# Depthwise convolution of a streaming encoder step: taps moved from TensorE to VectorE, weight blocks built on GpSimd, state copies on ScalarE

## The chip, the cores and the metric

The kernel runs on one core of a Trainium2 chip. The metric is device time in microseconds (us), the median of several runs of one launch. An execution under the hardware profiler gives the trace; its times count from the start of the profiled span.

## What is computed

One inference step of a two-layer encoder on 256 prompt tokens and 8 streams of 16 tokens, so 384 tokens of width 1024. Layer 0 mixes tokens with a Conformer convolution module, layer 1 with forgetting attention; every layer has a SwiGLU feed-forward block before and after its mixer. Only the convolution module matters here:

```python
def _conv_module(h, prev, pw1_w, pw1_b, dw_w, dw_b, cln_g, cln_b, pw2_w, pw2_b):
    u = h @ pw1_w + pw1_b
    u = u[..., :D_MODEL] * jax.nn.sigmoid(u[..., D_MODEL:])
    u_full = jnp.concatenate([prev.astype(u.dtype), u], axis=1)
    z = lax.conv_general_dilated(            # depthwise, 31 taps, causal
        u_full, dw_w.astype(u.dtype)[:, None, :], window_strides=(1,), padding='VALID',
        dimension_numbers=('NWC', 'WIO', 'NWC'), feature_group_count=D_MODEL) + dw_b
    z = jax.nn.silu(_layer_norm(z, cln_g, cln_b))
    return z @ pw2_w + pw2_b, u_full[:, -(CONV_K - 1):]
```

The second result, the last 30 gated rows of every stream, is the convolution state that is written out.

## The kernel before, in words

Activations stand feature-major: 128 channels on the partitions, 384 tokens along a row, eight such tiles d = 0 to 7. All matrix products run in three passes on split numbers (high and low parts). Weights come as units of 512 KB into a ring of four slots `raw`; ScalarE rounds each to `wH` and VectorE subtracts to get `wL` (`refill`, L816 and L1093). A TensorE unit of 24 matmuls waits for both.

The convolution stage is a loop over d, written out by hand on every engine, and each engine works strictly in the order of its own program.

- **TensorE** (L1736 to L1753): the first four units of `pw1` (tiles 0 and 1) come in `lead`. For d from 2 it computes unit A (values) and unit B (gates) of tile d, at d = 4 the matmul `shift(1)` between the two, some matmuls for a conditioning projection (`body_piece`), and then `taps(d - 3)`. `shift(1)` (L1618) takes the channel mean of the first finished tile, so it waits for z tile 0.
- **ScalarE** (L932 to L955): the copy of the shift into `cS` (at d = 4), a refill, the sigmoid of unit B (L939), a second refill, then eight DMA issues (L409) that shift the gated rows of tile d into the four-row layout that the TensorE taps read, then the square of tile d - 4 for the variance.
- **VectorE** (L1382 to L1404): waits for the sigmoid, makes the gated rows u (L1389, L1390), does two refills, and adds tile d - 3 together (`conv_out_tile`, L1379: TensorE's sum, the bias and VectorE's own taps, into z). Its own taps (`rest_taps`) stand ahead of the wait for the sigmoid.
- **GpSimd** (L742 to L756): residual scaling for the next layer norm (`residual(1)`, L723 and L725, 16 instructions), then centring of tile 0, running sums of z and of its square (L675, L684), and, after tile 4, the 16 copies of the convolution state (L752, L753).
- **SyncE** issues all other DMAs: weight units, conditioning pieces, the other eight row shifts of a tile, and the tap weights (`load_taps`).

Of the 31 taps 28 run on TensorE: seven groups of four taps, each with four blocks of 32 by 32 channels, for the prompt's 256 columns and the streams' 128, in all 56 matmuls a tile (`taps`, L1733). The diagonal blocks are built on the host, 448 KB a tile, and loaded into three places. The other three taps are VectorE's: per tap two instructions, which multiply a window of `uF` by a column and add to a running sum (`rstd` or `mS`). From tile 1 on the first of them subtracts `cS`.

The layer norm needs every tile's square and sum, so GpSimd's add chain and `conv_out_tile(7)` end the stage; then come the statistics on TensorE, conditioning products in the gap, and the projection `pw2`.

Of the kernel before, what the change touches and what calls it, by code (L numbers as in the profile page):

```python
# [17 lines left out]
ALU = mybir.AluOpType  # L18
ACT = mybir.ActivationFunctionType
AX = mybir.AxisListType  # L20

P = 128
# [10 lines left out]
HIST = CK - 1  # L33

QUADS = CK // 4
REST = CK - 4 * QUADS
UROW = HIST + SEQ + DB * (HIST + DS)
UW = UROW + 2
# [105 lines left out]
def build_program(nc, W, ADA0, ADA, par_d, con_d, x_d, c_d, conv_d, cw_d, kt_d, v_d, lf_d, wf_d,  # L145
                  y_o, kT_o, v_o, lf_o, conv_o, nc_d):
    with ExitStack() as ctx:
        place = [(nc.sbuf_base + 31) // 32 * 32]

        def at(name, shape, offset, dt=F32):  # L150
            return nc.alloc_sbuf_tensor_at(name, shape, dt, offset=offset)
# [7 lines left out]
        def sem(name):  # L159
            return ctx.enter_context(nc.semaphore(name))  # L160
# [15 lines left out]
        h32 = at("h32", [P, KT, T], hid + 3 * BLK)  # L176

        uF = at("uF", [P, KT, UW], hid)
        taps4 = at("taps4", [P, 2, QUADS + 1, P], hid + 4 * KT * UW)
        o4 = hid + 4 * KT * UW + 8 * (QUADS + 1) * P  # L180
# [5 lines left out]
        assert o4 + 56 * UW <= hid + 2 * FT * T * 4  # L186

        kvH = at("kvH", [P, KT, T], hid, F32R)
        kvL = at("kvL", [P, KT, T], hid + BLK, F32R)
# [69 lines left out]
        tapsT = at("tapsT", [P, QUADS, P], tmp.manual_sbuf_range[0])  # L259
# [51 lines left out]
        taps_in = [sem(f"taps_in{i}") for i in range(3)]  # L311
        u4_in = [sem(f"u4_in{i}") for i in range(4)]
        silu_done, rest_done = sem("silu_done"), sem("rest_done")
# [12 lines left out]
        y_done = sem("y_done")  # L326

        TAP_PLACE = ((0, 0), (1, 0), (0, 1), (1, 1), (0, 2), (2, 0), (0, 3), (1, 2))

        GATE_VEC = [V_L0 + 2, V_L0 + 5, V_L0 + 8, V_L1 + 2, V_L1 + 5, V_L1 + 8]

# [73 lines left out]
        def shifted_rows(queue, d, t):  # L406

            for g in range(4):
                queue.dma_start(shifted_tile(d, g)[32 * t:32 * t + 32, 0:UR], uF[32 * g:32 * g + 32, d, t:t + UR])\  # L409
                    .then_inc(u4_in[d % 4], 16)  # L410

        def tap_tile(d):

            s = TAP_PLACE[d][0]
            return tapsT[:] if s == 2 else taps4[:, s, 0:QUADS]

        def load_taps(queue, d):

            queue.dma_start(tap_tile(d), cw_d[d].rearrange("p (q c) -> p q c", q=QUADS))\
                .then_inc(taps_in[TAP_PLACE[d][0]], 16)  # L420

        block = ctx.enter_context(nc.Block())

# [2 lines left out]
        def _(sp):  # L426
# [105 lines left out]
            def conv_tile(d):  # L532

                sp.wait_ge(u_done, 2 + d + 1)
                if d > 3:
                    sp.wait_ge(cv_mm, d - 3)
                for t in range(2):
                    shifted_rows(sp, d, t)
                if 2 < d < KT - 1:
                    sp.wait_ge(cv_mm, d - 2)  # L540
                    load_taps(sp, d - 1 if d < KT - 2 else KT - 1)

            load_taps(sp, 0)
            load_taps(sp, 1)
            load_taps(sp, KT - 3)
            piece(B_CONV, 0)
            piece(B_CONV, 1)
            for i in range(4):
# [101 lines left out]
        def _(pool):  # L650
# [89 lines left out]
            op.then_inc(hist_ok, 1)  # L740
            pool.wait_ge(scaled_par, 2)
            residual(1)  # L742
            center(1, 0)
            for k in range(1, KT - 1):
                add_tile(1, k)
                add_square(1, k)
                if k == 4:
                    pool.wait_ge(u_done, 2 + KT)
                    pool.wait_ge(cv_mm, k + 1)
                    for d in range(KT):  # L750
                        to = conv_st[:, d] if d < KT - 1 else conv_end[:]
                        g.tensor_copy(to[:, 0:HIST], uF[:, d, SEQ:SEQ + HIST])  # L752
                        op = g.tensor_copy(  # L753
                            to[:, HIST:].rearrange("p (b t) -> p b t", b=DB),
                            uF[:, d, HIST + SEQ:UROW].rearrange("p (b t) -> p b t", b=DB)[:, :, DS:DS + HIST])
                    op.then_inc(hist_ok, 1)  # L756
            sums(2)
            modulate(2)
            residual(2)
# [49 lines left out]
        def _(act):  # L809
# [122 lines left out]
            for d in range(KT):  # L932
                j, n = d % 2, U_PW1 + 2 * d
                if d == 4:
                    shift(1)
                refill(n + RING, 2 * j)
                act.wait_ge(w_used, n + 2)
                act.wait_ge(u_done, d + 1)
                a.activation(sg[:, j, :], bank[2 * j + 1][:, 0:T], ACT.Sigmoid,  # L939
                             bias=pcol("pw1_b", KT + d)).then_inc(sig_done, 1)  # L940
                refill(n + RING + 1, 2 * j + 1)
                act.wait_ge(u_done, 2 + d + 1)
                if d > 3:
                    act.wait_ge(cv_mm, d - 3)
                shifted_rows(act, d, 2)
                if d == KT - 1:
                    act.wait_ge(cv_mm, KT - 3)
                    load_taps(act, KT - 2)
                shifted_rows(act, d, 3)
                if d > 3:  # L950
                    square(1, d - 4)
            square(1, KT - 4)
            square(1, KT - 3)
            square(1, KT - 2)
            square(1, KT - 1)  # L955
# [124 lines left out]
        def _(dve):  # L1080
# [270 lines left out]

            def rest_taps(d):

                total = (rstd, mS)[d % 2]
                acc = (total[:, 0:SEQ], total[:, SEQ:T].rearrange("p (b t) -> p b t", b=DB))
                shift = (cS[:, 0:SEQ], cS[:, SEQ:T].rearrange("p (b t) -> p b t", b=DB))
                if d > 0:
                    dve.wait_ge(cs_done, 2)
                if d > 1:
                    dve.wait_ge(z_ready, 2 + KT + d - 1)  # L1360
                for q in range(REST):
                    w = pcol("dw_rest", KT * q + d)
                    for part in range(2):
                        src = window(uF[:, d], 4 * QUADS + q)[part]
                        if q == 0 and d == 0:
                            op = v.tensor_scalar(acc[part], src, w, None, ALU.mult)
                        elif q == 0:
                            op = v.scalar_tensor_tensor(acc[part], src, w, shift[part], ALU.mult, ALU.subtract)
                        else:
                            dve.wait_ge(rest_done, 2 * REST * d + 2 * q + part - 1)  # L1370
                            op = v.scalar_tensor_tensor(acc[part], src, w, acc[part], ALU.mult, ALU.add)
                        op.then_inc(rest_done, 1)

            def conv_out_tile(d):

                dve.wait_ge(cv_mm, d + 1)
                dve.wait_ge(xa_done, KT + d + 1)
                dve.wait_ge(rest_done, 2 * REST * (d + 1))
                v.scalar_tensor_tensor(z[:, d, :], bank[4 + d % 2][:, 0:T], pcol("dw_b", d), (rstd, mS)[d % 2][:],  # L1379
                                       ALU.add, ALU.add).then_inc(z_ready, 1)  # L1380

            for d in range(KT):  # L1382
                j, n = d % 2, U_PW1 + 2 * d
                if d > 2:
                    rest_taps(d - 3)
                dve.wait_ge(sig_done, d + 1)
                A = bank[2 * j]
                uP, uS = window(uF[:, d], HIST)
                v.scalar_tensor_tensor(uP, A[:, 0:SEQ], pcol("pw1_b", d), sg[:, j, 0:SEQ], ALU.add, ALU.mult)  # L1389
                v.scalar_tensor_tensor(uS, A[:, SEQ:T].rearrange("p (b t) -> p b t", b=DB),  # L1390
                                       pcol("pw1_b", d), sg[:, j, SEQ:T].rearrange("p (b t) -> p b t", b=DB),
                                       ALU.add, ALU.mult).then_inc(u_done, 1)
# [12 lines left out]

# [127 lines left out]
        def _(pe):  # L1533
# [184 lines left out]
            def taps(d):  # L1718

                out = bank[4 + d % 2]  # L1720
                place, use = TAP_PLACE[d]
                weights = tap_tile(d)
# [260 lines left out]
def _tap_blocks(w):  # L1983

    taps = np.zeros((4 * QUADS, D), np.float32)
    taps[:] = w[:4 * QUADS]
    cw = np.zeros((KT, 4, 32, QUADS, 4, 32), np.float32)
    c = np.arange(32)
    cw[:, :, c, :, :, c] = taps.reshape(QUADS, 4, KT, 4, 32).transpose(4, 2, 1, 0, 3)
    return cw.reshape(KT, P, QUADS * P)  # L1990

def _constants():
# [78 lines left out]
```

## Time and profile before

| | us |
|---|---|
| median of 3 runs | 1589.62 |
| lowest and highest run | 1587.98 and 1590.3 |
| the profiled execution: its own time | 1591.82 |
| the profiled execution: its span | 1589.7 |
| TensorE busy | 1555.1 (98%) |
| VectorE busy | 793.6 (50%) |
| ScalarE busy | 598.6 (38%) |
| GpSimd busy | 284.9 (18%) |
| mean granted TensorE clock | 1.000 |

The span runs from the first to the last instruction of the profiled execution. Busy time tells how long an engine had an instruction in work; the chain of waits tells which work the end was waiting for. The convolution stage lies between 336 and 448 us.

### The profile page before, as it was taken

The numbers are of one execution on the slowest core, as the hardware profiler recorded it, in microseconds if no ns is written. First come the engines' busy times: TensorE is split into PE (matmuls) and PEld (weight loads), VectorE is DVE, ScalarE is ACT, GpSimd is POOL, SyncE is SP. The second block draws the span as 40 slices with busy tenths as digits, with TensorE's granted clock in tenths as the row PEclk, the third lists the DMA queues.
The fourth block names the chain that finished last, engine by engine and source line by source line (L and its number), as shares of the span: only waits on it lengthen the run. The fifth ranks groups of instructions, "written<-read, shape, count | busy, mean of one in ns | idle before, by whom it ended". The sixth has DMA issues, their size and how long they took to land.

```text
span 1589.7 us, 31088 instructions
## 1 busy us (share of the span) xinstructions
PE 1555.1 (98%) x12546; PEld 1492.9 (94%) x12546; DVE 793.6 (50%) x1250; ACT 598.6 (38%) x907; POOL 284.9 (18%) x317
## 2 busy tenths in 40 slices
PE   7999999999999999999999999999999999999998
PEld 6999999998789999999998999999997799999997
DVE  3443444475588434344663434344567684344443
ACT  3433333342155333333344333332346554333332
POOL 2200003250325000012340000012252051000121
PEclk9999999999999999999999999999999999999999
DMA  8645466579883555556417554566556724433441
GB/s 324 236 169 174 158 227 233 177 240 281 273 315 102 170 194 178 197 199 228 163 58 250 200 170 159 197 219 240 190 210 248 282 92 133 132 124 117 142 146 40
DMA packets 88717, 301.67 MB, mean 190 GB/s; under 512 B 10832, under 2 KB 16256, under 8 KB 87424
## 3 DMA queue, kind: packets, MB, share of 16 engines
q1 hardware_dynamic: 85408, 294.55, 54.1%
q10 hardware_dynamic: 3216, 5.80, 1.4%
q8 instruction: 68, 1.11, 0.3%
q14 instruction: 25, 0.20, 0.0%
HBM read 283.31 MB, written 6.32 MB: 182 GB/s over the span
## 4 chain that ended last, share of the span: by engine, by line
PE 90%; DVE 5%; ACT 2%; issue 1%; DMA 1%; POOL 0%; ACTq 0%; SPq 0%; DVEq 0%; POOLq 0%
PE bank L1546 72%; PE bank L1552 7%; PE bank L1572 4%; PE bank L1795 2%; PE bank L1733 1%; DVE wL L1093 1%; ACT wH L816 1%; PE bank L1888 1%; PE bank L1859 1%; DMA land<-ADA 0%; DVE z L1128 0%; PE bank L1830 0%; DVE z L1135 0%; DVE xa L1121 0%; DVE hL L1230 0%
## 5 line engine op out<-in xcount | busy, mean ns | idle before, releaser
L816 ACT ACTIVATE wH<-raw 128x1024 fp32r<-128x1024 f32 x324 | 341.8, 1059 | 506.4 <-PE bank L1546 469.0
L1546 PE MATMUL bank<-hH,wH 128*128 128x384 f32 x1496 | 503.0, 336 | 1.1 <-DVE wL L1093 1.0
L1546 PE MATMUL bank<-hH,wL 128*128 128x384 f32 x1496 | 500.0, 334 | 0.0
L1546 PE MATMUL bank<-hL,wH 128*128 128x384 f32 x1496 | 499.7, 334 | 0.0
L1093 DVE TENSOR_TENSOR wL<-raw,wH 128x1024 fp32r<-128x1024 f32 x324 | 405.5, 1277 | 178.4 <-ACT wH L816 175.7
L1546 PEld LDWEIGHTS bank<-hH,wH 128*128 128x128 f32 x1496 | 280.8, 188 | 5.8 <-DVE wL L1093 2.9
L1546 PEld LDWEIGHTS bank<-hL,wH 128*128 128x128 f32 x1496 | 280.9, 188 | 0.4
L1546 PEld LDWEIGHTS bank<-hH,wL 128*128 128x128 f32 x1496 | 280.8, 188 | 0.0
L1275 DVE TENSOR_TENSOR tmp<-sg,bank 128x384 f32<-128x384 f32 x88 | 48.7, 554 | 429.9 <-PE bank L1546 413.9
L1546 PE MATMUL bank<-hidH,wH 128*128 128x384 f32 x704 | 235.9, 335 | 0.0
L1546 PE MATMUL bank<-hidH,wL 128*128 128x384 f32 x704 | 235.3, 334 | 0.0
L1546 PE MATMUL bank<-hidL,wH 128*128 128x384 f32 x704 | 235.2, 334 | 0.0
L658 POOL TENSOR_TENSOR z<-z,cS 128x384 f32<-128x384 f32 x7 | 8.1, 1158 | 882.1 <-ACT cS L834 882.1
L892 ACT ACTIVATE sg<-bank 128x384 f32<-128x384 f32 x88 | 43.4, 493 | 252.1 <-PE bank L1546 234.5
L1546 PEld LDWEIGHTS bank<-hidH,wH 128*128 128x128 f32 x704 | 132.2, 188 | 1.2 <-issue 0.6
L1546 PEld LDWEIGHTS bank<-hidL,wH 128*128 128x128 f32 x704 | 132.2, 188 | 0.0
L1546 PEld LDWEIGHTS bank<-hidH,wL 128*128 128x128 f32 x704 | 132.2, 188 | 0.0
L1552 PE MATMUL bank<-hH,wH 128*128 128x384 f32 x232 | 79.5, 343 | 5.1 <-DVE hL L1230 3.9
L1552 PE MATMUL bank<-hL,wH 128*128 128x384 f32 x232 | 77.6, 334 | 1.1 <-issue 1.1
L1552 PE MATMUL bank<-hH,wL 128*128 128x384 f32 x232 | 77.7, 335 | 0.0
L684 POOL TENSOR_TENSOR sqs<-sqs,sqb 128x384 f32<-128x384 f32 x34 | 50.0, 1472 | 141.5 <-ACT sqb L846 141.5
L675 POOL TENSOR_TENSOR zs<-zs,z 128x384 f32<-128x384 f32 x31 | 47.0, 1515 | 46.3 <-DVE z L1264 46.3
(236 smaller groups left out, 1595.2 us busy)
## 6 DMA issues: line engine op xcount, KB each, us to landing
raw<-W SPq DMA_DIRECT2D x328, 512.0 KB, 3.8
araw<-ADA SPq DMA_DIRECT2D x52, 512.0 KB, 5.4
gapZ<-ADA SPq DMA_DIRECT2D x36, 512.0 KB, 5.7
land<-ADA SPq DMA_DIRECT2D x16, 512.0 KB, 10.0
gapE<-ADA SPq DMA_DIRECT2D x16, 512.0 KB, 4.2
KTb<-kt_d SPq DMA_DIRECT2D x8, 1024.0 KB, 7.3
Vb<-v_d SPq DMA_DIRECT2D x8, 1024.0 KB, 5.2
gapH<-ADA SPq DMA_DIRECT2D x12, 512.0 KB, 4.6
```

Of the source, the lines that this page charges most:

```text
L675: g.tensor_tensor(zs[:], zs[:], z[:, k, :], ALU.add).then_inc(ys_done, 1)
L684: g.tensor_tensor(sqs[:], sqs[:], sqb[:, k % 2], ALU.add).then_inc(sqs_done, 1)
L816: a.activation(wH[:, slot, :], raw[:, slot, :], ACT.Copy).then_inc(w_hi, 1)
L892: a.activation(sg[:, j, :], bank[2 * j][:, 0:T], ACT.Silu).then_inc(sg_done, 1)
L1093: v.tensor_tensor(wL[:, slot, :], raw[:, slot, :], wH[:, slot, :].bitcast(F32), ALU.subtract)\
L1275: v.tensor_tensor(tmp[:, j, :], sg[:, j, :], bank[2 * j + 1][:, 0:T], ALU.mult)\
L1546: op = mm(out, tile_w(w, slot, k), m[:, k0 + k, :], start=start and k == 0 and q == 0, stop=stop and k == nk - 1 and q == 2)
L1552: op = mm(bank[j][:, 0:T], tile_w(w, j, k), m[:, k, :], start=k == 0 and q == 0, stop=k == KT - 1 and q == 2)
L1572: op = mm(out[32 * j:32 * j + 32, 0:cols], cact[:, k, :], tile[:, cols * j:cols * j + cols], start=start, stop=stop)
L1733: op = mm(acc, weights[:, q, rows], src, start=q == 0, stop=q == QUADS - 1)
L1795: op = mm(bank[4 * half + t][:, :], h[:, k, tok], w[:, j, 512 * kk:512 * kk + 512], start=k == 0 and q == 0, stop=k == KT - 1 and q == 2)
L1859: op = nc.tensor.transpose(bank[4 + half][:, c * P:c * P + P], prS[buffer(n, half)][:, c0:c0 + P], ident)
```

## The change

TensorE keeps six groups of four taps, VectorE gets seven taps. VectorE's taps of tile d now accumulate in z tile d itself and stand right after the refills of step d, ahead of `conv_out_tile(d - 3)`; for tiles 0 to 3 they start without `cS`, which GpSimd subtracts afterwards for tiles 1 to 3 (`shift_taps`), and `conv_out_tile` of these waits for that. The tap blocks are no longer loaded: one DMA brings a table `tapw` of weights and a 32 by 32 unit matrix, and GpSimd multiplies the two into the blocks of a tile (`make_taps`, one instruction of 128 x 768). GpSimd makes tiles 0 to 2 right after `residual(1)`, and tile k + 2 at step k of its sum loop. The copies of the convolution state go from GpSimd to ScalarE.

```diff
-QUADS = CK // 4
+QUADS = 6
...
-                if 2 < d < KT - 1:
-                    sp.wait_ge(cv_mm, d - 2)
-                    load_taps(sp, d - 1 if d < KT - 2 else KT - 1)
-
-            load_taps(sp, 0)
-            load_taps(sp, 1)
-            load_taps(sp, KT - 3)
+
+            sp.dma_start(tapw[:], cw_d).then_inc(taps_in, 16)
...
+            def make_taps(d):
+
+                if d == 0:
+                    pool.wait_ge(taps_in, 16)
+                elif d > 2:
+                    pool.wait_ge(cv_mm, d - 2)
+                n = 4 * QUADS
+                g.tensor_tensor(tap_tile(d).rearrange("p (n c) -> p n c", n=n),
+                                tapw[:, n * d:n * d + n].unsqueeze(2).to_broadcast([P, n, 32]),
+                                tapw[:, n * KT:n * KT + 32].unsqueeze(1).to_broadcast([P, n, 32]), ALU.mult)\
+                    .then_inc(taps_made, 1)
+
+            def shift_taps(d):
+
+                pool.wait_ge(cs_done, 2)
+                pool.wait_ge(rest_done, 2 * REST * (d + 1))
+                g.tensor_tensor(z[:, d, :], z[:, d, :], cS[:], ALU.subtract).then_inc(taps_moved, 1)
+
+            make_taps(0)
+            make_taps(1)
+            make_taps(2)
             center(1, 0)
+            shift_taps(1)
             for k in range(1, KT - 1):
+                if k + 2 < KT:
+                    make_taps(k + 2)
+                if k + 1 < 4:
+                    shift_taps(k + 1)
                 add_tile(1, k)
                 add_square(1, k)
-                if k == 4:
...
@@ ScalarE
                 shifted_rows(act, d, 2)
-                if d == KT - 1:
-                    act.wait_ge(cv_mm, KT - 3)
-                    load_taps(act, KT - 2)
                 shifted_rows(act, d, 3)
                 if d > 3:
                     square(1, d - 4)
             square(1, KT - 4)
+            act.wait_ge(cv_mm, KT - 3)
+            for k in range(KT):
+                to = conv_st[:, k] if k < KT - 1 else conv_end[:]
+                a.activation(to[:, 0:HIST], uF[:, k, SEQ:SEQ + HIST], ACT.Copy)
...
+            op.then_inc(hist_ok, 1)
...
@@ VectorE
-                if d > 0:
+                acc, shift = two_parts(z[:, d]), two_parts(cS[:])
+                dve.wait_ge(xa_done, KT + d + 1)
+                dve.wait_ge(u_done, 2 + d + 1)
+                if d > 3:
                     dve.wait_ge(cs_done, 2)
...
             for d in range(KT):
                 j, n = d % 2, U_PW1 + 2 * d
-                if d > 2:
-                    rest_taps(d - 3)
                 dve.wait_ge(sig_done, d + 1)
...
                 refill(n + RING, 2 * j)
                 refill(n + RING + 1, 2 * j + 1)
+                if d < KT - 1:
+                    rest_taps(d)
                 if d > 2:
                     conv_out_tile(d - 3)
-            rest_taps(KT - 3)
+            rest_taps(KT - 1)
             conv_out_tile(KT - 3)
-            rest_taps(KT - 2)
+            modulation(B_CONV)
             conv_out_tile(KT - 2)
-            modulation(B_CONV)
-            rest_taps(KT - 1)
             conv_out_tile(KT - 1)
...
@@ TensorE, taps(d)
-                pe.wait_ge(taps_in[place], 16 * use + 16)
+                pe.wait_ge(taps_made, d + 1)
```

## Rows read from the trace of the kernel before

**Rows 1.** The page: the span, and busy time by engine.
```profile
span 1589.7 us, 31088 instructions
...
PE 1555.1 (98%) x12546; PEld 1492.9 (94%) x12546; DVE 793.6 (50%) x1250; ACT 598.6 (38%) x907; POOL 284.9 (18%) x317
```

**Rows 2.** Chain of waits, 330 to 480 us: start us, us, what.
```profile
343.18 16.88 PE bank L1546 x96
360.06 4.69 PE bank L1733 x112
364.75 4.36 PE bank L1546 x24
369.11 0.65 PE bank L1618 x2
369.76 4.16 PE bank L1546 x24
...
406.78 8.54 PE bank L1546 x48
...
437.51 0.63 DVE z L1379
...
442.49 2.40 issue
```

**Rows 3.** Timeline of VectorE, 300 to 450 us: start us, us, line, operation, tiles, count.
```profile
341.65 2.52 DVE L1093 TENSOR_TENSOR wL<-raw,wH 128x1024 fp32r<-128x1024 f32 x2
...
358.99 0.54 DVE L1366 TENSOR_SCALAR rstd<-uF,par 128x256 f32<-128x256 f32 x2
359.44 1.40 DVE L1371 SCALAR_TENSOR_TENSOR rstd<-uF,par,rstd 128x256 f32<-128x256 f32 x4
364.97 0.48 DVE L1389 SCALAR_TENSOR_TENSOR uF<-bank,par,sg 128x256 f32<-128x256 f32 x1 [4.13 <-ACT sg L939]
...
365.63 2.35 DVE L1093 TENSOR_TENSOR wL<-raw,wH 128x1024 fp32r<-128x1024 f32 x2
367.90 0.61 DVE L1379 SCALAR_TENSOR_TENSOR z<-bank,par,rstd 128x384 f32<-128x384 f32 x1
```

**Rows 4.** Timeline of ScalarE, 320 to 450 us; ACTq rows are DMA issues.
```profile
356.83 6.47 ACTq L409 DMA_DIRECT2D u<-uF  x8
...
364.37 0.56 ACT L939 ACTIVATE sg<-bank,par 128x384 f32<-128x384 f32 x1
...
420.15 0.81 ACTq L419 DMA_DIRECT2D taps<-cw_d  x1
...
423.56 0.94 ACT L846 ACTIVATE sqb<-z 128x384 f32<-128x384 f32 x2 [6.68 <-issue]
```

**Rows 5.** Timeline of GpSimd, 300 to 465 us.
```profile
340.44 0.56 POOL L723 TENSOR_SCALAR xa<-z,gA,bP 128x256 f32<-128x256 f32 x1 [0.68 <-DVE bP L1349]
...
349.77 2.48 POOL L725 TENSOR_SCALAR xa<-z,gA,bA 128x128 f32<-128x128 f32 x1
...
432.03 1.00 POOL L675 TENSOR_TENSOR zs<-zs,z 128x384 f32<-128x384 f32 x1
...
434.92 0.99 POOL L684 TENSOR_TENSOR sqs<-sqs,sqb 128x384 f32<-128x384 f32 x1
```

**Rows 6.** GpSimd's line L661: count, duration ns min/median/max, first and last start.
```profile
L661 POOL TENSOR_TENSOR xa<-xa,cS x8: 1834/2346/2853, 240.1 to 1503.2; 128x768 f32<-128x768 f32 x8
```

**Rows 7.** Timeline, 238.5 to 247 us, GpSimd and then VectorE.
```profile
240.05 4.65 POOL L661 TENSOR_TENSOR xa<-xa,cS 128x768 f32<-128x768 f32 x2
...
243.26 2.53 DVE L1093 TENSOR_TENSOR wL<-raw,wH 128x1024 fp32r<-128x1024 f32 x1 [2.06 <-ACT wH L816]
```

**Rows 8.** Timeline of VectorE near the stage's end: taps beside GpSimd's work.
```profile
427.35 1.65 DVE L1371 SCALAR_TENSOR_TENSOR rstd<-uF,par,rstd 128x256 f32<-128x256 f32 x4
...
431.60 4.47 DVE L1368 SCALAR_TENSOR_TENSOR mS<-uF,par,cS 128x128 f32<-128x128 f32 x1
```

**Rows 9.** Windows: stretch, its us, busy us (count) of PE, PEld, DVE, ACT, POOL; granted clock, DMA share, GB/s.
```profile
442.00:444.00 2.00, 0.49 (x18) 0.22 (x8) 1.46 (x3) 1.70 (x4) 0.00 (x0) 1.00 1.07 421
```

More of the change, by code:

```diff
@@ L178, in build_program @@
         uF = at("uF", [P, KT, UW], hid)
-        taps4 = at("taps4", [P, 2, QUADS + 1, P], hid + 4 * KT * UW)
-        o4 = hid + 4 * KT * UW + 8 * (QUADS + 1) * P
+        taps4 = at("taps4", [P, 2, UNIT], hid + 4 * KT * UW)
+        o4 = hid + 4 * KT * UW + 8 * UNIT
         conv_in = at("conv_in", [P, KT, DB, HIST], o4)
@@ L185, in build_program @@
         assert o4 + 4 * KT * DB * HIST <= hid + 3 * BLK and o4 + 4 * (KT - 1) * HIST * NG <= hid + 3 * BLK
-        assert o4 + 56 * UW <= hid + 2 * FT * T * 4
+        tapw = at("tapw", [P, KT * 4 * QUADS + 32], o4 + 56 * UW)
+        assert o4 + 56 * UW + 4 * (KT * 4 * QUADS + 32) <= hid + 2 * FT * T * 4
         kvH = at("kvH", [P, KT, T], hid, F32R)
@@ L258, in build_program @@
         om = at("om", [P, 2, P], epS.manual_sbuf_range[0])
-        tapsT = at("tapsT", [P, QUADS, P], tmp.manual_sbuf_range[0])
+        tapsT = at("tapsT", [P, QUADS * P], tmp.manual_sbuf_range[0])
+        assert tmp.manual_sbuf_range[0] + 4 * QUADS * P <= zs.manual_sbuf_range[0]
         sg_off = sg.manual_sbuf_range[0]
@@ L310, in build_program @@
         hist_ok, sig_done, u_done, cv_mm = (sem(n) for n in ("hist_ok", "sig_done", "u_done", "cv_mm"))
-        taps_in = [sem(f"taps_in{i}") for i in range(3)]
+        taps_in, taps_made = sem("taps_in"), sem("taps_made")
         u4_in = [sem(f"u4_in{i}") for i in range(4)]
-        silu_done, rest_done = sem("silu_done"), sem("rest_done")
+        silu_done, rest_done, taps_moved = sem("silu_done"), sem("rest_done"), sem("taps_moved")
         kf_done, vs_done, f_mm, lf_chain, ncum_done, lfo_done = (sem(n) for n in (
@@ L326, in build_program @@
         y_done = sem("y_done")
-        TAP_PLACE = ((0, 0), (1, 0), (0, 1), (1, 1), (0, 2), (2, 0), (0, 3), (1, 2))
         GATE_VEC = [V_L0 + 2, V_L0 + 5, V_L0 + 8, V_L1 + 2, V_L1 + 5, V_L1 + 8]
@@ L410, in shifted_rows, with two_parts @@
                     .then_inc(u4_in[d % 4], 16)
+        def two_parts(ap):
+            return ap[:, 0:SEQ], ap[:, SEQ:T].rearrange("p (b t) -> p b t", b=DB)
         def tap_tile(d):
[L414 to L420, printed above, removed]
+            return tapsT[:] if d % 3 == 2 else taps4[:, d % 3, 0:QUADS * P]
         block = ctx.enter_context(nc.Block())
@@ L742, in _ @@
             residual(1)
+            def make_taps(d):
[15 more added lines that the diff above has]
+            make_taps(2)
             center(1, 0)
+            shift_taps(1)
             for k in range(1, KT - 1):
+                if k + 2 < KT:
+                    make_taps(k + 2)
+                if k + 1 < 4:
+                    shift_taps(k + 1)
                 add_tile(1, k)
                 add_square(1, k)
-                if k == 4:
[L748 to L756, printed above, removed]
             sums(2)
@@ L952, in _ @@
             square(1, KT - 4)
+            act.wait_ge(cv_mm, KT - 3)
+            for k in range(KT):
+                to = conv_st[:, k] if k < KT - 1 else conv_end[:]
+                a.activation(to[:, 0:HIST], uF[:, k, SEQ:SEQ + HIST], ACT.Copy)
+                op = a.activation(to[:, HIST:].rearrange("p (b t) -> p b t", b=DB),
+                                  uF[:, k, HIST + SEQ:UROW].rearrange("p (b t) -> p b t", b=DB)[:, :, DS:DS + HIST],
+                                  ACT.Copy)
+            op.then_inc(hist_ok, 1)
             square(1, KT - 3)
@@ L1352, in rest_taps @@
             def rest_taps(d):
-                total = (rstd, mS)[d % 2]
-                acc = (total[:, 0:SEQ], total[:, SEQ:T].rearrange("p (b t) -> p b t", b=DB))
-                shift = (cS[:, 0:SEQ], cS[:, SEQ:T].rearrange("p (b t) -> p b t", b=DB))
-                if d > 0:
+                acc, shift = two_parts(z[:, d]), two_parts(cS[:])
+                dve.wait_ge(xa_done, KT + d + 1)
+                dve.wait_ge(u_done, 2 + d + 1)
+                if d > 3:
                     dve.wait_ge(cs_done, 2)
-                if d > 1:
-                    dve.wait_ge(z_ready, 2 + KT + d - 1)
                 for q in range(REST):
@@ L1364, in rest_taps @@
                         src = window(uF[:, d], 4 * QUADS + q)[part]
-                        if q == 0 and d == 0:
+                        if q == 0 and d < 4:
                             op = v.tensor_scalar(acc[part], src, w, None, ALU.mult)
@@ L1376, in conv_out_tile @@
                 dve.wait_ge(cv_mm, d + 1)
-                dve.wait_ge(xa_done, KT + d + 1)
-                dve.wait_ge(rest_done, 2 * REST * (d + 1))
-                v.scalar_tensor_tensor(z[:, d, :], bank[4 + d % 2][:, 0:T], pcol("dw_b", d), (rstd, mS)[d % 2][:],
+                if 0 < d < 4:
+                    dve.wait_ge(taps_moved, d)
+                else:
+                    dve.wait_ge(rest_done, 2 * REST * (d + 1))
+                v.scalar_tensor_tensor(z[:, d, :], bank[4 + d % 2][:, 0:T], pcol("dw_b", d), z[:, d, :],
                                        ALU.add, ALU.add).then_inc(z_ready, 1)
@@ L1720, in taps @@
                 out = bank[4 + d % 2]
-                place, use = TAP_PLACE[d]
-                weights = tap_tile(d)
-                pe.wait_ge(taps_in[place], 16 * use + 16)
+                weights = tap_tile(d).rearrange("p (q c) -> p q c", q=QUADS)
+                pe.wait_ge(taps_made, d + 1)
                 pe.wait_ge(u4_in[d % 4], 256 * (d // 4) + 256)
@@ L1986, in _tap_blocks @@
     taps[:] = w[:4 * QUADS]
[L1987 to L1990, printed above, removed]
+    of = taps.reshape(QUADS, 4, KT, 4, 32).transpose(1, 4, 2, 0, 3).reshape(P, KT * 4 * QUADS)
+    return np.concatenate([of, np.tile(np.eye(32, dtype=np.float32), (4, 1))], 1)
 def _constants():
```

## The prediction

> **What bounds the kernel now.** The page comes first: TensorE is busy for 1555.1 of the 1589.7 us [rows 1], so an edit pays only where TensorE waits, or where it has less to do. The chain of waits through the convolution stage says where: from 343.18 us matmuls follow each other without a gap, units (L1546) and tile 0's taps in 4.69 us, the shift matmul at 369.11 between units A and B of tile 4, and the last unit until 406.78 + 8.54 = 415.32 [rows 2]. Four tap groups are left by then, and `conv_out_tile(7)` ends at 437.51 + 0.63 = 438.14 [rows 2]: I call the 22.8 us between these points the tail. The other engines' timelines say how much room each step has. VectorE, ScalarE and GpSimd are under half busy on average, but that average says nothing about the start of the stage, which decides here.
>
> **Less work on TensorE.** 48 matmuls instead of 56: 4.69 x 6/7 = 4.02 us a tile, 0.67 less. Groups 1 to 3 stand in TensorE's unbroken run, 3 x 0.67 = **-2.0 us**. Group 0's gain disappears in the next wait, and groups 4 to 7 belong to the tail.
>
> **The order on VectorE.** Seven taps of a tile are 14 instructions: two of the first kind, 0.54 us, and six pairs at 1.40 / 2 = 0.70 [rows 3], together 4.74 us instead of 1.94. In the steady loop they fit: 0.66 for u (365.63 - 364.97), 2.27 for two refills (367.90 - 365.63), 4.74 and 0.61 make 8.3 us against TensorE's 8.54 + 4.02. But at step 3 they stand ahead of `conv_out_tile(0)`. Its result is what the shift matmul waits for, and behind that matmul, on TensorE, stand unit B of tile 4 and everything else. Before, `conv_out_tile(0)` began at 367.90 and the shift at 369.11 just followed unit A [rows 2, 3]. So I follow the new chain to it:
>
> - Refills of step 0 end at 341.65 + 2.52 = 344.17 [rows 3]. Taps(0) 4.74, u(1) 0.66, refills 2.27, taps(1) 4.74, u(2) 0.66: 357.2.
> - Then ScalarE: from the first shift issue of tile 2 to the sigmoid of tile 3 took 364.37 - 356.83 = 7.54, the eight issues alone 6.47 [rows 4]; u(3) came 0.60 after that [rows 3, 4]. With 0.1 for the wake-up, 8.25: u(3) at 365.5. VectorE's refills and taps(2), 7.0 us, lie beside it with 1.2 to spare.
> - u(3) 0.66, refills 2.27, taps(3) 4.74, `conv_out_tile(0)` 0.61: 373.75.
>
> Unit A of tile 4 would end at 369.11 - 0.67 = 368.44, so TensorE waits 5.3 us. Shift and unit B (0.65 + 4.16 [rows 2]) end at 378.6, against 373.92 before: **+4.65 us**, with nothing in VectorE's way.
>
> **GpSimd in VectorE's way.** `residual(1)` keeps GpSimd at work from 340.44 to 349.77 + 2.48 = 352.25; it gets two or three of its 16 instructions done before VectorE's refills begin at 341.65, so about 14 are still to come [rows 3, 5]. Before, VectorE then idled until u(1); now it has its taps there. Behind the residuals GpSimd makes three sets of blocks. No row shows that operation; nearest is L661, the same engine, operation, 128 x 768 size and a broadcast operand: 1.83 us undisturbed [rows 6]. Its longest, 2.85, is the other end [rows 6], but that one was waiting as well; I take 1.83, and three times that is 5.5.
>
> Can the two work side by side? The trace says no, where both read SBUF and VectorE has two operands there. Two L661 fill 240.05 to 244.7; VectorE's refill that begins at 243.26 takes 2.53 us instead of 2.35 / 2 and ends when GpSimd's second does [rows 3, 7]. Worse, a VectorE tap of 128 columns, half of a 0.70 pair, took 4.47 us from 431.60: it stood still through four GpSimd additions in a row, from 432.03 to 434.92 + 0.99 [rows 5, 8]. In the other direction the residual of 349.77 took 2.48 us, because it waited for two refills [rows 5]. So each make_taps that runs beside VectorE's taps or refills stops one of them. From 344 us on VectorE has almost no free time on the chain above, and TensorE needs the first blocks at 360 us. I charge all three, 5.5 us. For the residuals I take the delay that four taps had beside GpSimd's copies, 1.65 - 1.40 [rows 3, 8], 0.06 each, times 14: 0.9. Bounds: nothing if VectorE keeps the interface, and some 7 more if each of the 14 holds it for its whole length (half a us). Sum **+6.4 us**.
>
> **The tail.** Counted from the end of the last unit. ScalarE squares tile 3 only behind its last eight issues: 423.56 - 415.32 = 8.24 before, less 0.81 for the tap load that is gone [rows 4]: 7.4, square done 7.9. GpSimd adds that square (1.00 [rows 5]) and only then may make the blocks of tile 6: 10.8. TensorE is through with taps(5) at 8.0 and waits 2.8; taps(6) ends at 14.8. Meanwhile GpSimd adds tile 4 and its square and makes tile 7's blocks, until 14.6. taps(7) ends at 18.8, `conv_out_tile(7)` at 19.45. VectorE's taps(7) run from 4.6 to 9.4 and meet the start of this GpSimd chain; one wait of a tap pair makes it 19.8 (bounds 19.4 and 21.5). Against 22.8: **-3.0 us**. What the old tail loses to the 4.47 us tap and to the tap load is in the 22.8.
>
> **Edits at nothing.** The 16 state copies on ScalarE stand between the squares of tiles 4 and 5: at most 16 x 0.47 (half of the 0.94 of two 128 x 384 squares [rows 4]) = 7.5 us, from 8.3 to 15.8. The square of tile 5 is wanted on GpSimd at about 15.6, so they are covered by the block making; without that cover they would cost up to 2 us. Seven tap loads less on SyncE, and about 3.6 MB (8 x 448 KB) less traffic: TensorE's units wait for no DMA in this stretch [rows 2], so 0, with a gain of under 1 us as the other bound; the waits that SyncE loses had nothing urgent behind them. `shift_taps` and the later blocks run between two steps, with steps to spare. The 2.40 us in which TensorE waits for nothing visible at 442.49 [rows 2] may go or be met elsewhere, as TensorE has 64 matmuls fewer ahead of it: I leave it, bounds -2.4 and +2.4.
>
> **Sum** against the profiled execution: -2.0 + 4.65 + 6.4 - 3.0 = +6.05; its span goes to about 1595.7, its own time from 1591.82 to 1597.9. That execution is 2.2 above the median of 1589.62; the median goes to **1595.7 us**, slower by 0.4%.
>
> **Rivals.**
> *VectorE keeps the interface.* If its 14 chained instructions leave GpSimd no entry, as two refills did at 349.77 [rows 5], the +6.4 falls away. GpSimd then gets the blocks of tile 0 done some us after 360, but that delay of TensorE lies inside the 5.3 us which it would wait at the shift anyway. Result -2.0 + 4.65 - 3.0 = -0.35: 1589.3 us, no change. It decides at 344 to 357 us: this case, if taps(0) and taps(1) take about 4.7 us each. Against it speaks the tap of 431.60 [rows 8].
> *The clock falls.* In the forecast TensorE waits about 11 us at the shift. The trace holds no such wait inside the run; across the 2.40 us gap the granted clock stayed 1.00, the 2.4 GHz level [rows 9]. If it fell, shift and unit B would run at half of it: at most 0.65 + 4.16 more, about +4.5, 1600.2 us. The Trainium skill (TensorE: Matmul & The Clock Gate, "What's actually happening") says that an idle TensorE is throttled from 2.4 to 1.2 GHz and that activity releases it; no run here shows a fall.
> *The blocks of tiles 6 and 7 are not late.* If GpSimd had them early, the tail would be four groups and one sum, 4 x 4.02 + 0.63 = 16.7, another 3.1 us: 1592.6 with GpSimd winning, 1586.2 with VectorE winning. The program's order speaks against it.
>
> **Numbers.** A measurement of this kernel can tell about 0.2%, 3.2 us, from no change. The forecast has 0.56, its own range 1593 to 1598.5 from the lock's bounds; VectorE winning 0.22; the clock 0.14; no late blocks 0.08, of which a half is faster. The forecast and the clock are slower: 0.70. VectorE winning is the same in most of its range, faster with the 2.40 us gap gone and a short tail: 0.04. That makes faster 0.08 and same 0.22. The range takes in the VectorE case and the clock: 1588 to 1600.5.
>
> **What would show it.** Right: in the changed trace a TensorE wait of about 11 us ahead of L1618, released by `conv_out_tile(0)` (5 in the VectorE case); VectorE taps or refills between 344 and 364 us of 1 to 5 us each, beside GpSimd's blocks; tap groups of 4.0 us; a wait of taps(6) for the blocks of some 3 us; about 20 us from the last unit to `conv_out_tile(7)`. Wrong: the shift runs without a wait, or u(3) comes at 365 or earlier, or the blocks take much longer than 1.83 us and taps(0) itself waits for them beyond 368 us.

## Result, and the profile after

The median is **1596.06 us** (five runs, 1595.19 to 1599.26). The kernel before, run beside it, has 1588.9: a ratio of 1.0046, 95% interval 1.0036 to 1.0057. That is slower by 7.3 us by the ratio (7.2 by the medians), where the sum said 6.05. The forecast holds in its number and in the places where TensorE waits. Two of its terms are wrong, in opposite directions.

The profiled execution took 1599.26 us itself, the longest of the five, with a span of 1597.3. First the page, for [rows 1]. TensorE has 128 matmul records less, yet it is no less busy over the whole span. In the stage it is, by 2.8 us (111.9 against 114.7), although the matmuls at half clock took 3.1 us more there; outside the stage the same number of records kept it busy for 3.3 us more than before.

```profile
span 1597.3 us, 30904 instructions
...
PE 1555.7 (97%) x12418; PEld 1494.0 (94%) x12418; DVE 816.2 (51%) x1314; ACT 602.0 (38%) x923; POOL 291.0 (18%) x312
```

TensorE's waits between 336 and 470 us (released by; us in total, times, longest). The trace before has no wait at the shift at all [rows 2].

```profile
PE bank L1632 <- DVE z L1395: 9.1, 1, 9.1
PE bank L1746 <- POOL taps L745: 3.8, 1, 3.8
PE bank L1560 <- DVE wL L1109: 0.8, 1, 0.8
```

The chain of waits in the same stretch, for [rows 2] (start us, us, what). L1403 makes the gated rows u, L1385 are VectorE's taps, L1395 is `conv_out_tile`, L1632 the shift matmul, L1560 a unit, L1746 TensorE's taps, L745 GpSimd's blocks and L1586 the conditioning products in the gap (the gap block below).

```profile
342.52 0.48 DVE uF L1403
...
354.42 7.86 DVE z L1385 x12
...
378.50 0.54 DVE z L1395
...
379.09 1.65 PE bank L1632 x2
380.73 6.28 PE bank L1560 x24
...
388.02 3.90 PE bank L1746 x96
...
436.71 1.45 POOL taps L745
438.16 0.04 issue
438.20 8.01 PE bank L1746 x192
...
448.99 5.38 PE bank L1586 x192
454.37 12.78 PE bank L1566 x72
...
468.12 0.50 ACT cS L845
```

Before, this chain was TensorE from 343.18 on. Now it leads through VectorE and ScalarE until `conv_out_tile(0)` ends at 379.04. The shift and unit B behind it take 1.65 and 6.28 us instead of 0.65 and 4.16. Further down the blocks of tile 6 release taps(6), and the 2.40 us in which nothing visible held TensorE are gone: L1586 runs through in 5.38 us.

VectorE's timeline, for [rows 3], and then GpSimd's, for [rows 5].

```profile
346.20 4.60 DVE L1385 SCALAR_TENSOR_TENSOR z<-uF,par,z 128x256 f32<-128x256 f32 x12
...
354.34 7.94 DVE L1385 SCALAR_TENSOR_TENSOR z<-uF,par,z 128x256 f32<-128x256 f32 x12
...
365.58 4.03 DVE L1385 SCALAR_TENSOR_TENSOR z<-uF,par,z 128x256 f32<-128x256 f32 x12
...
446.28 0.62 DVE L1395 SCALAR_TENSOR_TENSOR z<-bank,par,z 128x384 f32<-128x384 f32 x1 [3.28 <-PE bank L1746]
```

```profile
356.05 3.14 POOL L745 TENSOR_TENSOR taps<-tapw 128x768 f32<-128x768 f32 x2
359.15 1.67 POOL L745 TENSOR_TENSOR tapsT<-tapw 128x768 f32<-128x768 f32 x1
...
436.67 1.48 POOL L745 TENSOR_TENSOR taps<-tapw 128x768 f32<-128x768 f32 x1
```

Twelve taps take 4.03 us with GpSimd still, 4.60 beside the residuals, and 7.94 beside the last three residuals and the three block instructions (356.05 to 360.82).

ScalarE's timeline, for [rows 4]: the sigmoids of tiles 4 and 7 follow the last unit of their tile, and L857 squares tile 3 (and then 4).

```profile
387.05 0.58 ACT L950 ACTIVATE sg<-bank,par 128x384 f32<-128x384 f32 x1 [4.84 <-PE bank L1560]
...
426.54 0.58 ACT L950 ACTIVATE sg<-bank,par 128x384 f32<-128x384 f32 x1 [3.10 <-PE bank L1560]
...
435.11 0.94 ACT L857 ACTIVATE sqb<-z 128x384 f32<-128x384 f32 x2 [7.05 <-issue]
```

```profile
372.00:376.00 4.00, 0.00 (x0) 0.00 (x0) 4.00 (x9) 0.00 (x0) 0.00 (x0) 0.87 0.96 335
376.00:380.00 4.00, 0.91 (x3) 0.61 (x3) 3.03 (x9) 0.00 (x0) 0.00 (x0) 0.50 1.01 259
380.00:384.00 4.00, 4.00 (x13) 3.70 (x12) 0.00 (x0) 1.44 (x2) 2.66 (x3) 0.50 0.70 162
...
440.00:444.00 4.00, 4.00 (x104) 2.96 (x100) 0.62 (x1) 0.52 (x1) 4.00 (x5) 1.00 1.02 406
```

Cut at the same points, the two traces give (us):

| stretch | before | after | change | forecast |
|---|---|---|---|---|
| first u(0) row to the sigmoid of tile 4 | 32.97 | 44.53 | +11.56 | +11.05 |
| to the sigmoid of tile 7 | 41.39 | 39.49 | -1.90 | -2.0 |
| to the end of `conv_out_tile(7)` | 22.78 | 20.36 | -2.42 | -3.0 |
| to the copy of the next shift into `cS` | 23.15 | 21.22 | -1.93 | 0, bounds 2.4 |
| the stage | 120.29 | 125.60 | +5.31 | +6.05 |

So the stage carries 5.3 of the 7.3 us.

### The profile page after: what moved, and what is told of

The parts are those of the page before. It is cut to its first block, busy times and chain, and to the rows that moved or that the text cites. A ratio compares the mean times of both kernels' runs of the same rounds, so it can differ in the third digit from the quotient of the medians.

```text
span 1597.3 us, 30904 instructions
## 1 busy us (share of the span) xinstructions
PE 1555.7 (97%) x12418; PEld 1494.0 (94%) x12418; DVE 816.2 (51%) x1314; ACT 602.0 (38%) x923; POOL 291.0 (18%) x312
## 4 chain that ended last, share of the span: by engine, by line
PE 86%; DVE 7%; issue 3%; ACT 2%; ACTq 1%; POOL 1%; DMA 1%; SPq 0%; DVEq 0%; POOLq 0%
PE bank L1560 69%; PE bank L1566 8%; PE bank L1586 4%; DVE wL L1109 2%; PE bank L1808 1%; DVE z L1385 1%; ACT wH L827 1%; PE bank L1746 1%; ACTq L410 1%; DVE hL L1246 1%; PE bank L1901 1%; PE bank L1872 1%; DVE z L1144 0%; PE bank L1711 0%; DMA land<-ADA 0%
## 5 line engine op out<-in xcount | busy, mean ns | idle before, releaser
L1560 PE MATMUL bank<-hH,wH 128*128 128x384 f32 x1496 | 504.1, 337 | 1.0 <-DVE wL L1109 1.0
L1560 PE MATMUL bank<-hH,wL 128*128 128x384 f32 x1496 | 500.9, 335 | 0.0
L1560 PE MATMUL bank<-hL,wH 128*128 128x384 f32 x1496 | 500.7, 335 | 0.0
L1109 DVE TENSOR_TENSOR wL<-raw,wH 128x1024 fp32r<-128x1024 f32 x324 | 409.9, 1290 | 172.9 <-ACT wH L827 170.1
L1560 PEld LDWEIGHTS bank<-hH,wH 128*128 128x128 f32 x1496 | 281.6, 188 | 5.5 <-DVE wL L1109 2.9
L1560 PEld LDWEIGHTS bank<-hL,wH 128*128 128x128 f32 x1496 | 281.6, 188 | 0.6 <-issue 0.3
L1560 PEld LDWEIGHTS bank<-hH,wL 128*128 128x128 f32 x1496 | 281.5, 188 | 0.0
L1560 PE MATMUL bank<-hidH,wH 128*128 128x384 f32 x704 | 235.9, 335 | 0.0
L1560 PE MATMUL bank<-hidH,wL 128*128 128x384 f32 x704 | 235.2, 334 | 0.0
L1560 PE MATMUL bank<-hidL,wH 128*128 128x384 f32 x704 | 235.2, 334 | 0.0
L1560 PEld LDWEIGHTS bank<-hidH,wH 128*128 128x128 f32 x704 | 132.2, 188 | 1.2 <-DVE z L1280 0.6
L1560 PEld LDWEIGHTS bank<-hidL,wH 128*128 128x128 f32 x704 | 132.2, 188 | 0.0
L1560 PEld LDWEIGHTS bank<-hidH,wL 128*128 128x128 f32 x704 | 132.1, 188 | 0.0
L1566 PEld LDWEIGHTS bank<-hH,wH 128*128 128x128 f32 x232 | 43.5, 188 | 10.4 <-DVE hL L1246 4.8
```

Source lines behind the costliest of these rows:

```text
L1109: v.tensor_tensor(wL[:, slot, :], raw[:, slot, :], wH[:, slot, :].bitcast(F32), ALU.subtract)\
L1560: op = mm(out, tile_w(w, slot, k), m[:, k0 + k, :], start=start and k == 0 and q == 0, stop=stop and k == nk - 1 and q == 2)
L1566: op = mm(bank[j][:, 0:T], tile_w(w, j, k), m[:, k, :], start=k == 0 and q == 0, stop=k == KT - 1 and q == 2)
```

## The experiments

Ratios are to the kernel before, run beside each; "stage" is the table's last line in the one profiled execution of each kernel.

| kernel | median us | ratio, 95% interval | stage us | against before |
|---|---|---|---|---|
| e1_sum_first | 1586.85 | 0.9984 (0.9974 to 0.9994) | 116.43 | -3.9 |
| e2_filler | 1596.36 | 1.0045 (1.0033 to 1.0057) | 126.23 | +5.9 |
| e3_blocks_later | 1593.41 | 1.0022 (1.0013 to 1.0031) | 122.76 | +2.5 |
| e4_tail_blocks | 1592.57 | 1.0022 (1.0012 to 1.0031) | 122.57 | +2.3 |
| e5_all | 1583.54 | 0.9959 (0.9944 to 0.9974) | 113.35 | -6.9 |
| e6_twice | 1601.11 | 1.0069 (1.0056 to 1.0083) | 130.28 | +10.0 |
| e7_seven_groups | 1588.52 | 0.9988 (0.9979 to 0.9997) | 117.88 | -2.4 |
| e8_tail_filler | 1586.94 | 0.9978 (0.9969 to 0.9987) | 115.46 | -4.8 |
| e9_one_early | 1580.99 | 0.9942 (0.9929 to 0.9956) | 110.19 | -10.1 |

### The order on VectorE (e1)

```diff
             for d in range(KT):
+                if d == 3:
+                    conv_out_tile(0)
                 dve.wait_ge(sig_done, d + 1)
...
-                if d > 2:
+                if d > 3:
                     conv_out_tile(d - 3)
```

> Only the place of conv_out_tile(0) on VectorE changes: ahead of the wait for the sigmoid of step 3. Theory (the order on VectorE makes TensorE wait at the shift matmul, and the wait lets the clock fall): conv_out_tile(0) follows VectorE's taps of tile 2 and ends at about 370.2 us of the changed kernel's trace, when unit A of tile 4 ends at 370.0. TensorE's wait of 9.1 us ahead of the shift shrinks to under 1 us, the granted clock stays 1.00, the shift takes 0.65 us instead of 1.65 and unit B 4.2 instead of 6.28: 12 us less in all, 1584 us, which is 5 us faster than the kernel before. Rival (VectorE is simply too slow here, whatever the order): the wait moves to another place of the stage, to a unit or a tap group that waits for VectorE, and the gain is under 4 us, 1592 or more.

One sum moved ahead of a wait gives 0.62% back (1.0046 against 0.9984), 9.9 us. There is no wait at the shift: VectorE's seven taps and GpSimd's blocks beside them no longer hold TensorE there. It is 2.9 us short of the 1584 expected, and a row of TensorE's timeline (its second number the us that the group took) and two windows say where:

```profile
425.38 6.73 PE L1748 MATMUL bank<-u,taps 128*32 128x256 f32 x96 [3.76 <-POOL taps L745]
```

```profile
424.00:426.00 2.00, 0.62 (x8) 0.40 (x12) 0.00 (x0) 2.00 (x9) 2.00 (x2) 0.50 1.01 387
426.00:428.00 2.00, 2.00 (x28) 0.83 (x20) 0.00 (x0) 0.05 (x1) 2.00 (x3) 0.50 1.02 408
```

The wait for the blocks of tile 6 is as long as in the changed kernel, but here the clock falls in it: taps(6) and (7) took 10.62 us together instead of 8.01.

### The clock at the shift (e2)

```diff
                     if d == 4:
+                        for _ in range(40):
+                            mm(bank[5][:, 0:P], cact[:, 0:4, :].rearrange("p k c -> p (k c)"),
+                               cact[:, 0:4, :].rearrange("p k c -> p (k c)"), start=True, stop=True)
                         shift(1)
```

> 40 small matmuls (128 x 128, 0.21 us each by their size, 8.5 us) that nothing reads fill TensorE's wait ahead of the shift matmul. Theory (the clock fell because of the wait): the granted clock stays 1.00, the shift takes 0.65 us and unit B 4.2, and the kernel gains 3 us against the changed kernel: 1593. Rival (the slow shift and unit B come from something else, for instance from the DMA traffic at that time): the clock still falls and the time stays at 1596, or gets longer by what the small matmuls run over the wait.

The clock did stay up through the shift's wait, as this window shows:

```profile
374.00:378.00 4.00, 3.70 (x29) 3.24 (x28) 3.07 (x9) 0.00 (x0) 0.00 (x0) 1.00 0.96 255
```

The sigmoid of tile 4 came 41.87 us after u(0) instead of 44.53, so the fall costs at least 2.7 us. Yet the kernel is no faster: the clock fell in the tail instead (0.50 from 432 to 436), taps(6) and (7) took 10.56 us, and 0.74 us went in the gap block. The expected gain in time failed; the price of the fall at the shift stands.

### The blocks on VectorE's path (e3, e6)

```diff
             make_taps(0)
-            make_taps(1)
-            make_taps(2)
             center(1, 0)
+            make_taps(1)
             shift_taps(1)
+            make_taps(2)
```

> GpSimd makes the blocks of tiles 1 and 2 only after the shift has come (behind its centring), so only tile 0's block is made beside VectorE's taps. Theory (a block instruction stops VectorE's two-operand taps for its whole length): VectorE's taps of tile 1, 8.6 us in the changed kernel against 4.5 to 5.1 for tiles 0 and 2, take about 5.6; the shift comes 3 us earlier, TensorE's wait is 6 us instead of 9.1; 1593, or 1592 if the clock also stays low for a shorter time. Rival (the taps of tile 1 are slow for another reason): no change within 1 us.

```diff
                 n = 4 * QUADS
+                if d < 3:
+                    g.tensor_tensor(tap_tile(d)...)
+                    pool.wait_ge(taps_dup, d + 1)
                 g.tensor_tensor(tap_tile(d)...)
```

> The changed kernel, with each of the first three block instructions on GpSimd done twice. Theory (they stop VectorE's two-operand taps): three more instructions of 1.5 us lie beside VectorE's taps of tile 1 and 2, VectorE's taps of tile 1 stretch from 8.6 to 11 us or more, the shift matmul comes 4 to 4.5 us later, and the time is 1600 us. Rival (VectorE's taps and GpSimd's blocks hardly disturb each other): the blocks of tile 0 still come before TensorE wants them or 2 us after, where TensorE would wait at the shift anyway; no change, 1596.

Both came out as expected in time. VectorE's taps(1), in e3 with one block instruction beside them, and in e6 with six (timeline of each):

```profile
352.07 5.48 DVE L1385 SCALAR_TENSOR_TENSOR z<-uF,par,z 128x256 f32<-128x256 f32 x12
```

```profile
353.22 11.83 DVE L1392 SCALAR_TENSOR_TENSOR z<-uF,par,z 128x256 f32<-128x256 f32 x12
```

From u(1) to u(2), VectorE needs 9.01 us with one block instruction (e3), 10.25 with two (e9), 11.48 with three (the changed kernel) and 15.36 with six (e6): 1.24, 1.23 and 3 x 1.29 us. So each costs VectorE about 1.25 us, a little less than its own 1.48. GpSimd's blocks do hold up VectorE's taps, as the prediction had it (I call this the lock), and the price adds up from one block to the next.

In e3 the shift's wait shrinks from 9.1 to 5.5 us and the clock still falls (0.57 from 370 to 374). The sigmoid of tile 4 comes 4.5 us sooner after u(0). VectorE saved 2.5 of that; 1.1 is a shorter stretch on ScalarE between u(2) and u(3), and 0.9 a milder fall of the clock. The tail took 1.7 us longer; its clock was at 0.50 from 432 to 435.

In e6 the time is right in part by luck: the sum of tile 0 came 3.5 us later after u(0) and the sigmoid of tile 4 3.0 us later, where 4 to 4.5 were expected, and another 1.7 us came from the tail, where the clock fell too.

### The tail (e4)

```diff
-                if k + 2 < KT:
+                if k < 4:
                     make_taps(k + 2)
...
                 add_tile(1, k)
+                if k == 3:
+                    make_taps(6)
+                    make_taps(7)
                 add_square(1, k)
```

> GpSimd makes the blocks of tiles 6 and 7 at step 3, ahead of the addition of tile 3's square, which comes late because ScalarE issues eight DMAs ahead of that square. Theory (this order makes TensorE wait 3.8 us ahead of the taps of tile 6): the wait goes, the last unit to conv_out_tile(7) takes 16.7 us instead of 20.4, and the kernel gains 3.7 us: 1592.4. Rival (the stage's end hangs on the add chain on GpSimd and on the squares, not on the blocks): the statistics start no earlier, gain under 1 us.

As expected: the tail is 16.72 us, the 16.7 of the rival "not late". In the chain of waits (start us, us, what) the taps run unbroken:

```profile
426.54 11.88 PE bank L1749 x288
...
439.76 11.31 DMA gapC<-ADA
...
451.12 0.65 PE bank L1589 x16
```

Behind them a new wait shows: the last conditioning pieces, which SyncE can only issue behind the row shifts of tile 7, land 0.6 us too late.

### All three, and what was late next (e5, e9)

e5 puts the edits of e1, e3 and e4 together.

> The three edits of e1, e3 and e4 together. Theory (three separate losses: the order on VectorE, the blocks beside VectorE's taps, the late blocks of tiles 6 and 7): from the first gated rows to the sigmoid of tile 7 as in e1, 72.2 us; from there to conv_out_tile(7) as in e4, 16.7; then as in e4 8.4 us to the first matmul of pw2. That is 97.3 against 107.0 in the kernel before: 1580 us, faster than both kernels by 9 us or more. Rival (with the stage shorter, the end waits for the conditioning pieces that are loaded into the block places after taps(6)): the 8.4 us grow and the time is 1583 to 1585.

It beats both kernels, and stays 3.5 us above the 1580 expected. The time is the rival's (1583 to 1585), but the rival's reason is not what the trace shows: TensorE waits 0.5 us for the conditioning pieces. Two rows of its timeline show what is late:

```profile
376.29 4.11 PE L1751 MATMUL bank<-u,taps 128*32 128x256 f32 x96 [1.54 <-POOL taps L745]
...
428.44 0.38 PE L1751 MATMUL bank<-u_own,taps 128*32 128x256 f32 x1 [1.65 <-issue]
```

The shift is early now, but the blocks of tile 1, made behind `center`, are not. e9 moves that one back:

```diff
             make_taps(0)
-            center(1, 0)
             make_taps(1)
+            center(1, 0)
             shift_taps(1)
             make_taps(2)
```

> The kernel of e5_all, but the blocks of tile 1 are made ahead of center, together with those of tile 0; only those of tile 2 wait until after the shift. In e5_all TensorE stood 1.54 us for the blocks of tile 1 and 1.1 us for nothing visible in the same place, because GpSimd made them only after the shift had come back through ScalarE. Theory: one more block instruction beside VectorE's taps of tile 1 costs VectorE 1.2 us, which it has to spare now, so the 2.6 us go: about 0.16% below e5_all, 1581 us where the kernel before has 1590. Rival: the end waits for the last conditioning pieces, which SyncE issues after the row shifts of tile 7 (TensorE waited for them 0.5 us in e5_all): then a part of the 2.6 us turns up as a longer wait there, and the time stays at 1582.5 to 1583.5. A second rival: the extra block instruction delays the sum of tile 0 past the end of unit A, TensorE waits at the shift by about 1 us, and 1 us of the gain goes.

1580.99 us, as expected: **0.58% faster than the kernel before**, 1.0% below the changed one. Both waits are gone, and so is any wait at the shift (chain of waits):

```profile
368.76 0.65 PE bank L1637 x2
369.40 4.17 PE bank L1565 x24
...
413.05 11.88 PE bank L1751 x288
...
426.65 10.74 DMA gapC<-ADA
```

A wait of 0.4 us for the conditioning pieces (`gapC`) is left.

The text on record put the second piece of e5 (1.1 us) at the same place; it was the 1.65 us ahead of taps(7), in the tail. Those taps also wait for the row shifts of tile 7. In e5 ScalarE issued the last of them at 422.98, 7.99 us after the sigmoid of tile 7, and it landed 5.4 us later, at 428.4, just when taps(7) began (428.44). In e9 it was issued 7.05 us after the sigmoid, landed 4.7 us later, at 424.8, and taps(7) followed without a gap. So in these two traces only about half of e9's gain lies where the edit was to act. That the shift landed sooner because of the edit isn't shown: the profiled execution of e5 was 1.6 us above its median, and the wait may belong to that execution alone.

### What six groups are worth (e7)

```diff
-QUADS = 6
+QUADS = CK // 4
```

on e5, so TensorE keeps its 28 taps, and VectorE its three.

> e5 with seven tap groups on TensorE and three taps on VectorE, as before the change; the blocks are still made by GpSimd (128 x 896). It isolates the move of four taps to VectorE. Theory (TensorE is the bound of the loop and of the tail): 8 groups of 4.69 instead of 4.02 us, 5.4 us more than e5. Rival (only the four groups in the unbroken run count, the tail hangs on other things): 2.7 us more than e5.

The difference is 4.98 us by the medians, against 5.4 expected. So the taps moved are worth about 5 us once the order is right, and the rest of the change with the new orders gives 2: in e7 the tail is 19.56 us instead of 22.78. The 5 us is a net figure: e5 holds the waits of 1.54 and 1.65 us, where e7 waits 0.9 for its taps, and e7 holds a stop of 1.88 us in the gap block (shown below), where e5 has none.

### The clock in the tail (e8)

e1 with 16 matmuls that nobody reads ahead of taps(6):

```diff
-                pe.wait_ge(taps_made, d + 1)
...
+                if d == KT - 2:
+                    for _ in range(16):
+                        mm(out[:, 0:P], cact[:, 0:4, :].rearrange("p k c -> p (k c)"),
+                           cact[:, 0:4, :].rearrange("p k c -> p (k c)"), start=True, stop=True)
+                pe.wait_ge(taps_made, d + 1)
```

> e1, with 16 small matmuls that nothing reads in TensorE's wait of 3.8 us ahead of the taps of tile 6. In e1's trace the granted clock fell to 0.50 in that wait and the taps of tile 6 took 6.6 us instead of 4.0. Theory (the wait lets the clock fall, and that costs 2.6 us): the clock stays at 1.00, taps(6) takes 4.0, the time is 1584.2 us. Rival (the slow taps have another cause, such as late row shifts): taps(6) is as slow as in e1, 1586.9.

The clock is 1.00 throughout, and taps(6) and (7) take 8.00 us, 2.6 less than in e1. But 1.6 of those come back at once, as a stop of 1.60 us in the gap block, which e1 does not have. In time 0.06% is left of the gain, within the intervals: the theory holds for the clock and the taps, and its 1584.2 us failed.

**That stop is the 2.40 us of [rows 2].** TensorE's timeline in four kernels, in this order: before, e7, e2, e8.

```profile
441.88 0.61 PE L1572 MATMUL bank<-gapL,cact 128*32 128x128 f32 x14
444.89 1.17 PE L1572 MATMUL bank<-gapL,cact 128*32 128x128 f32 x33 [2.40 <-issue]
```

```profile
440.49 0.61 PE L1591 MATMUL bank<-gapL,cact 128*32 128x128 f32 x14
442.98 1.17 PE L1591 MATMUL bank<-gapL,cact 128*32 128x128 f32 x33 [1.88 <-issue]
```

```profile
450.17 0.61 PE L1586 MATMUL bank<-gapC,cact 128*32 128x128 f32 x13
451.52 1.72 PE L1586 MATMUL bank<-gapC,cact 128*32 128x128 f32 x51 [0.74 <-issue]
```

```profile
438.43 1.92 PE L1588 MATMUL bank<-gapC,cact 128*32 128x128 f32 x61
441.94 0.41 PE L1588 MATMUL bank<-gapC,cact 128*32 128x128 f32 x3 [1.60 <-issue]
```

Counted from the gap block's start, TensorE stops after 32 + 48 + 14 = 94 records before and in e7, whose TensorE program is the same; after 32 + 48 + 48 + 13 = 141 in e2; and after 32 + 48 + 48 + 61 = 189 in e8. e2 has 128 - 80 = 48 records less ahead of the block than before, e8 has 128 - 32 = 96: 94 + 48 = 142 and 94 + 96 = 190. So the stop sits, within one record, at one place of TensorE's program, whatever the other engines do. In each of the four the trace has one packet on the queue of kind "instruction" just then, from 442 to 443, 440 to 441, 449 to 450 and 439 to 440 us, and TensorE goes on 1.5 to 3 us after it began. The first of them, of the kernel before (queue and kind: packets, MB, share of 16 engines):

```profile
q8 instruction: 1, 0.02, 6.8%
```

That TensorE waits there for the next piece of its own program is the reading; no run took that load away. The packet by itself says little, since in the trace of the kernel before one comes every 4 to 16 us between 388 and 470 us, and no other stop of this kind is seen there; the count of records says more. The Trainium skill (Runtime: NRT & Kernel Launch, "Instruction fetch mechanics") has an engine's program streamed in blocks while it runs, at a cost that is mostly hidden; by this reading 0.7 to 2.4 us were not hidden here. In the changed kernel the place lies 94 + 128 - 192 = 30 records into the next block, which took 12.78 us there and 12.71 in e2: no stop is seen.

## Why the prediction was right

**Less work on TensorE.** -1.90 measured, -2.0 forecast; the group took 3.90 to 4.04 us where 4.02 stood.

**The order on VectorE and GpSimd in its way.** Forecast together: `conv_out_tile(0)` ends 39.16 us after u(0) (373.75 + 6.4 - 340.99). Measured: 36.52. e1 shows that the order is what makes TensorE wait. Of the 2.6 us too much, two terms carry most:
- The lock's mechanism held, but its size, 6.4, is the term that was furthest off. The blocks cost 3 x 1.25 = 3.8 us, not 5.5: L661 was a poor neighbour (1.83 us where a block takes 1.48), and VectorE does not lose even the whole 1.48. The residuals cost 0.7 in taps(0) (5.2 against 4.5 undisturbed) and some 0.3 in taps(1): 1.0 where 0.9 stood. That is 4.8, 1.6 less. A line that the charge leaned on was misread: in [rows 7] VectorE's refill ends at 243.26 + 2.53 = 245.79, 1.1 us after GpSimd's second instruction (244.70) and not with it. It was held up all the same, by 1.35 us.
- Seven taps take 4.5 us undisturbed, not 4.74: three tiles, 0.7 less.

**The clock.** The forecast left it out and gave it 0.14 as a rival; it happened. The price is (1.65 - 0.65) + (6.28 - 4.16) = 3.1 us, inside the rival's 4.5. e2 takes the cause away and finds at least 2.7. The Trainium skill (TensorE: Matmul & The Clock Gate, "What's actually happening") has an idle TensorE at 1.2 GHz until activity releases it; the windows at 0.50 agree. The gap of 2.40 us without a fall, by which I judged it, didn't speak for an idle time of 9.1. The 2.6 too much and the 3.1 left out make the sum come out right by 0.5: the number is better than its reasons.

**The tail.** -2.42 against -3.0. The square of tile 3 began 8.57 us after the sigmoid, not 7.4: ScalarE's last row shifts took up the time of the tap load that is gone. Blocks of 1.48 instead of 1.83 gave part of it back. The wait is 3.8 where 2.8 stood, and e4 shows that it is all order: 16.72 without it.

**Edits at nothing.** The state copies took 3.3 us on ScalarE of the 7.5 allowed, beside GpSimd's work, and TensorE did not wait for them. The 2.40 us left unpriced went: the last stretch is 1.93 shorter, near its lower bound.

**The range.** 1593 to 1598.5 is called the lock's bounds, but these bounds as stated, 0 and some 13.4 us, would give 1589.3 and 1602.7.

**The other rivals.** VectorE does not keep the interface: 8.6 us for taps(1) against the 4.7 it needed. The Trainium skill (SBUF — State Buffer, "Who interferes with whom") says that a VectorE instruction with two SBUF inputs contends with a GpSimd instruction that reads SBUF; the 1.25 us per block instruction agree.

What stays open: every kernel here is 0.4 to 2.0 us slower against before than its stage says (the changed one 7.3 against 5.3, e7 1.9 gained against 2.4). Single profiled executions can't say where that is. One sign in all ten is what a term common to them would give: the one execution of the kernel before that all stages are compared with was 1.6 to 2.9 us above that kernel's medians. Whether those lay in its stage isn't shown.

## What to carry to other kernels

When work moves to an engine with idle time, look at what stands behind it in that engine's program: seven taps made the stage 5 us longer where they stood ahead of a sum that TensorE needed, and were worth 5 us where the sum and the blocks came in time. Two idle engines are not two free ones if their operands meet: count the short instruction of the one as time of the other, 1.25 us each here. And a wait of the pacing engine has a second price, its clock afterwards, so a reordering is judged by the whole stage: e2 and e8 removed a fall and got little of it back in time.

## What the runs showed of the hardware, unexpected

- The same 3.8 us wait for the blocks of tile 6 left the clock at 1.00 in the trace of the changed kernel and halved it in e1, e2, e3 and e6: taps(6) and (7) took 8.01 us there, and 10.62, 10.56, 9.69 and 9.70 in these.
- TensorE's stop of 0.7 to 2.4 us is bound to a place in its own program, and adding or removing matmuls ahead of it moves it by as many records, within one. A change can gain or lose 2 us by that alone.
- VectorE's price for a GpSimd instruction beside it was below that instruction's own length, 1.25 against 1.48 us, and about the same for the second as for the sixth (1.24, 1.23 and 1.29).
